# Two transformer blocks on one core: the layers' attention with values in column strips, outputs turned by the matmul, a fourth logits buffer and turns one unit later

## The chip, the core and the metric

The kernel runs on one core of a Trainium2 chip, in fp32 throughout. TensorE does the matmuls and the transposes (called turns here) and writes to PSUM; VectorE, ScalarE and GpSimd work on SBUF and, the first two, on PSUM; DMA queues bring the weights. The engines run side by side and wait for each other on semaphores. The metric is the time of one execution on the device in microseconds. The profile is of one such execution.

## The reference

The program computes a first block (two gated feed-forward networks around a mixer of three attentions) and then a second block of two layers on 256 tokens of width 1024. The change lies in the attention of those two layers: a causal latent attention of 8 heads (MLA) and a sparse attention of 8 heads with three branches (compressed, selected, window), whose branches are gated and summed. With 256 tokens all four 64-token blocks are selected.

```python
# mla_mixer, per block of 128 queries
s = (einsum(qn, k_nope) + einsum(qr, k_rope)) * scale
p = masked_softmax(s, kpos <= qpos)
o = einsum('bhqk,bkhd->bqhd', p, v)                      # 8 heads of 64

# nsa_mixer, per block of 128 queries
p_c = masked_softmax(qi.kc - slopes * (t - c_end), c_end <= t);  o_c = p_c.vc
p_s = masked_softmax(qi.kg - slopes * dist, mask_s);             o_s = p_s.vg
p_w = masked_softmax(qi.kw - slopes * dist, mask_w);             o_w = p_w.vw
return gi[..., 0:1] * o_c + gi[..., 1:2] * o_s + gi[..., 2:3] * o_w

# second_block, per layer
mix = concatenate([o_a, o_b], axis=-1) @ w_out[l]
x = layer_norm(DEEPNORM_ALPHA * x + mix, ln1_g[l], ln1_b[l])
```

## The kernel before

Each engine has its own program, written out in order; nothing reorders it but the semaphores. The attention of a layer is a list of 26 units, `UNITS_2`. A unit is one step of softmax attention on one block of 128 queries (a tile; there are two): K is the compressed branch of all 8 heads, S (selected), W (window) and M (MLA) are two heads each. Tile 0 has 128 keys, one block of keys; tile 1 has 256, two blocks. Before, the list began with the K units of both tiles, then came S0, W0, S1, W1, S2, W2, S3, W3, M0 to M3 of tile 0, and the same of tile 1. The function `attend` stands once on each of three engines and walks this list in steps, each engine with several units in hand:

- TensorE, step j: scores of unit j (L1190, into one of two PSUM banks; it waits until the logits of unit j-2 are out of it), turns of unit j-2 (L1206, the probabilities transposed block by block, so that keys stand on the partitions), values of unit j-3 (L1232).
- VectorE, step j: logits of unit j (L2357 adds the bias or mask and takes the row's maximum, L2360 turns its sign), `mid` of unit j-1 where the unit has one (K only), and `output` of unit j-3: reciprocal of the row sum (L2403), the gate (L2413), and the scaling of the values out of PSUM into the rows `O1` (L2419 adds to what is there, L2421 writes).
- ScalarE, step j: the copy of the turned probabilities of unit j-2 out of PSUM (L1702, into one of two buffers), then the exponentials of unit j (L1692), with the row sums as a side result.

The logits have three buffers in turn, `lbuf`. In the first steps TensorE also does four pieces of a matmul for the memory's values (L1538, `between`). Values put the probabilities (128 queries as columns) on the stationary side and stream 64 columns of values; the output has queries on the partitions.

The finished rows `O1` are then turned by TensorE, eight transposes for each tile (L1116, batches `E_O`), and copied by ScalarE into `XT` (L1603, L1609, L1610), the operand of the output product `shared_product` (L844). That product is made of seven smaller ones by a Strassen scheme; the first four need only tile 0 of `XT`, the others wait for sums of `XT` which VectorE makes after its attention.

The cross-attention further on in each layer (`UNITS_X`, kind X, 256 keys) uses the same `attend`. Its units have a `mid` (L2378, L2382) that scales the probabilities by the reciprocal of their sum ahead of the turn, its values (L1221) come out already turned, and ScalarE copies them to `XT` (L1711 to L1714). TensorE's matmuls of 32 output columns at L1493 (the compression of keys) go to four strips of 32 partitions in turn.

## Time and profile before

| what | value |
|---|---|
| median of the runs before | 1696.79 us (1696.77 to 1696.97, 3 runs) |
| the profiled execution's time | 1696.81 us |
| its span in the profile | 1694.9 us |
| TensorE busy | 98% of the span |
| VectorE busy | 72% |
| ScalarE busy | 21% |
| mean granted clock of TensorE | 0.998 of full speed |

The span runs from the first to the last instruction; 1.9 us of the time lie around it. An fp32 matmul stands in the trace as two instructions, a transpose as one. The duration of a matmul group is longer than its share of the engine's time, since matmuls overlap: the distance from one group's start to the next one's is what it takes of the engine, and the end of its duration is when its result is there. The same holds, by less, for VectorE.

### The profile page before, as it was taken

The numbers are of one execution on the slowest core, as the hardware profiler recorded it, in microseconds if no ns is written. First come the engines' busy times: TensorE is split into PE (matmuls) and PEld (weight loads), VectorE is DVE, ScalarE is ACT, GpSimd is POOL, SyncE is SP. The second block draws the span as 40 slices with busy tenths as digits, with TensorE's granted clock in tenths as the row PEclk, the third lists the DMA queues.
The fourth block names the chain that finished last, engine by engine and source line by source line (L and its number), as shares of the span: only waits on it lengthen the run. The fifth ranks groups of instructions, "written<-read, shape, count | busy, mean of one in ns | idle before, by whom it ended". The sixth has DMA issues, their size and how long they took to land.

```text
span 1694.9 us, 22817 instructions
## 1 busy us (share of the span) xinstructions
PE 1665.5 (98%) x8726; PEld 1281.4 (76%) x8726; DVE 1223.2 (72%) x2230; ACT 352.5 (21%) x893; POOL 212.7 (13%) x139
## 2 busy tenths in 40 slices
PE   7999999999999999999999999999999999999998
PEld 6887488877847886477784969994687767699953
DVE  6777467976787777573376778996844685789995
ACT  2111000034511111112270212220012531222210
POOL 1222211121021212211001000002120000000021
PEclk9999999999999999999999999999999999999999
DMA  9685454524176555346513536444447206265440
GB/s 320 194 230 177 146 199 162 175 80 149 51 232 213 160 164 184 124 145 178 207 51 131 155 125 194 156 170 153 158 121 252 100 1 224 71 226 177 150 173 25
DMA packets 163755, 267.07 MB, mean 158 GB/s; under 512 B 4279, under 2 KB 106477, under 8 KB 163519
## 3 DMA queue, kind: packets, MB, share of 16 engines
q1 hardware_dynamic: 157902, 248.66, 43.8%
q0 software_dynamic: 5008, 15.91, 3.3%
q8 instruction: 70, 1.15, 0.3%
q10 hardware_dynamic: 736, 1.05, 0.3%
q14 instruction: 39, 0.31, 0.1%
HBM read 262.52 MB, written 2.03 MB: 156 GB/s over the span
## 4 chain that ended last, share of the span: by engine, by line
PE 90%; DVE 5%; DVEq 2%; issue 1%; ACT 1%; DMA 1%; SPq 0%; ACTq 0%
PE psum L1017 19%; PE psum L886 16%; PE psum L1065 13%; PE psum L952 12%; PE psum L844 7%; PE psum L1275 4%; PE psum L1481 3%; PE psum L1538 3%; PE psum L1190 3%; PE psum L1116 3%; PE psum L1232 2%; PE psum L825 2%; PE psum L1104 2%; PE psum L1206 1%; PE psum L1221 1%
## 5 line engine op out<-in xcount | busy, mean ns | idle before, releaser
L695 POOL TENSOR_TENSOR work<-ring,work 128x1024 f32<-128x1024 f32 (+2 forms) x59 | 147.4, 2499 | 791.5 <-DVE work L2199 791.5
L2191 DVE TENSOR_TENSOR work<-ring 128x1024 f32<-128x1024 f32 (+2 forms) x102 | 122.0, 1196 | 83.3 <-PE psum L1065 74.3
L1065 PE MATMUL psum<-ring,work 128*128 128x512 f32 x352 | 160.8, 592 | 0.0
L2195 DVE TENSOR_TENSOR ring<-ring 128x1024 f32<-128x1024 f32 (+2 forms) x104 | 131.7, 1267 | 7.7
L2199 DVE TENSOR_TENSOR work<-ring 128x1024 f32<-128x1024 f32 (+2 forms) x102 | 122.6, 1202 | 7.6
L1065 PEld LDWEIGHTS psum<-ring,work 128*128 128x128 f32 x352 | 66.4, 190 | 81.1 <-issue 79.9
L1065 PE MATMUL psum<-work 128*128 128x512 f32 x264 | 122.5, 592 | 0.0
L1017 PE MATMUL psum<-x_t,work 128*128 128x128 f32 x832 | 101.4, 275 | 0.0
L1017 PE MATMUL psum<-work,ring 128*128 128x128 f32 x832 | 101.4, 275 | 0.0
L1017 PE MATMUL psum<-x_t,ring 128*128 128x128 f32 x832 | 97.4, 275 | 1.6 <-ACT x_t L1610 1.6
L1017 PEld LDWEIGHTS psum<-x_t,work 128*128 128x128 f32 x832 | 97.1, 192 | 0.0
L1017 PEld LDWEIGHTS psum<-work,ring 128*128 128x128 f32 x832 | 97.1, 192 | 0.0
L1017 PEld LDWEIGHTS psum<-x_t,ring 128*128 128x128 f32 x832 | 95.0, 192 | 2.4 <-issue 2.4
L1065 PEld LDWEIGHTS psum<-work 128*128 128x128 f32 x264 | 49.7, 190 | 62.0 <-issue 60.3
L2823 DVE SCALAR_TENSOR_TENSOR work<-work 128x254 f32<-128x254 f32 (+1 forms) x176 | 83.5, 526 | 3.3
L886 PE MATMUL psum<-ring,work 128*128 128x256 f32 x352 | 83.2, 379 | 0.0
L886 PE MATMUL psum<-ring,x_t 128*128 128x256 f32 x352 | 81.7, 386 | 1.5 <-DMA ring<-in_ffn_w_gate_dram 1.3
L886 PE MATMUL psum<-work,x_t 128*128 128x256 f32 x352 | 82.9, 379 | 0.0
L1190 PE MATMUL psum<-work 128*128 128x256 f32 (+2 forms) x384 | 79.5, 338 | 0.3 <-DVE stat L2360 0.3
L886 PEld LDWEIGHTS psum<-ring,x_t 128*128 128x128 f32 x352 | 67.9, 194 | 12.2 <-DMA ring<-in_ffn_w_gate_dram 2.4
L1692 ACT ACTIVATE work<-work,stat 128x256 f32<-128x256 f32 (+1 forms) x136 | 61.6, 453 | 66.5 <-DVE stat L2360 65.6
L886 PEld LDWEIGHTS psum<-ring,work 128*128 128x128 f32 x352 | 66.9, 190 | 9.1
(304 smaller groups left out, 2865.6 us busy)
## 6 DMA issues: line engine op xcount, KB each, us to landing
ring<-in_ffn_w_up_dram SPq DMA_DIRECT2D x66, 1024.0 KB, 7.9
ring<-in_w_in_dram SPq DMA_DIRECT2D x21, 2048.0 KB, 7.9
ring<-in_ffn_w_down_dram SPq DMA_DIRECT2D x20, 2048.0 KB, 7.8
ring<-in_ffn_w_gate_dram SPq DMA_DIRECT2D x22, 1024.0 KB, 5.7
ring<-in_xa_wkv_dram SPq DMA_DIRECT2D x8, 2048.0 KB, 9.5
ring<-in_w_out_dram SPq DMA_DIRECT2D x6, 2048.0 KB, 10.9
ring<-in_xa_wq_dram SPq DMA_DIRECT2D x4, 2048.0 KB, 7.9
ring<-in_xa_wo_dram SPq DMA_DIRECT2D x4, 2048.0 KB, 11.3
```

Of the source, the lines that this page charges most:

```text
L695: nc.gpsimd.tensor_tensor(t4, quarters(n, chunks, pitch)[2], t2, ALU.subtract).then_inc(fourth_ready, 1)
L844: last = mm(share_bank(p), acts[p][:, q, :], rhs[:, i, :], start=(q == 0), stop=(q == KD // 2 - 1))
L886: last = mm(corners(j)[p], acts[p][:, i, :], rhs[:, i, :], start=(i == 0), stop=(i == KD // 2 - 1))
L952: last = mm(row_corners(j)[p][:, 0:pitch // 2], acts[p][:, i, :], rhs[:, i, :], start=(i == 0), stop=(i == KD // 2 - 1))
L1017: last = mm(corners(j)[p][:, c * P:(c + 1) * P], weights[:, i, c * P:(c + 1) * P], acts[p][:, i, :], start=(i == 0), stop=(i == KD // 2 - 1))
L1065: last = mm(sums[p], acts[p][:, q, :], rhs[:, i, :], start=(q == 0), stop=(q == KF // 2 - 1))
L1190: last = mm(PS[:, o:o + x["keys"]], q, k[:, 0:x["keys"]], start=(c == 0), stop=(c == len(pairs) - 1))
L1275: last = mm(row_corners(q + 1)[p], acts_of_gates[p][:, i, :], rhs[:, i, :], start=(i == 0), stop=(i == KD // 2 - 1))
L2191: v.tensor_tensor(t3, b22, b12, ALU.subtract)
L2195: v.tensor_tensor(b12, b12, b11, ALU.subtract)
L2199: v.tensor_tensor(t2, b22, b12, ALU.subtract).then_inc(forms_ready, 1)
L2823: last = v.scalar_tensor_tensor(dst, UP[:, q, 0:T - t], CWT[:, 2 - t, k:k + 1], dst, ALU.mult, ALU.add)
```

## The change

In both layers' attention, and there alone:

- The list of units is by tile: K, then S and W, then M of tile 0; then the same of tile 1.
- S, W, M and K now have a `mid`: VectorE scales the probabilities by the reciprocal of their sum, for K, S and W times the gate, ahead of the turn. `output` is gone for these kinds.
- Values put 64 columns of values on the stationary side and stream 128 columns of turned probabilities. The output is turned: head dimensions on the partitions, the unit's two heads on partitions 0 to 63 and 64 to 127 (two column strips). S and W have no values step of their own apart from W's, which does both; M works in pairs likewise. K's values go first, on all 128 partitions in four matmuls of 128 columns; S and W add to them in the same PSUM bank. M uses the other bank.
- ScalarE copies a whole bank of four heads' pairs to `XT` at the end of a tile's W units and of its M units (`turned_rows_out`). The rows `O1`, their turns and the copies of these (`E_O`, `turn_mixed`, `turned_rows`) are gone; `shared_product` waits for the units instead.
- `lbuf` has four buffers, the fourth in the space of `O1`.
- `attend` gets a distance `ahead`, 3 here and 2 elsewhere: turns and copies of unit j-3 and values of unit j-4 stand in step j, `mid` of unit j-2.

```diff
-B_LAYER = 35
-(E_X, E_CQ, E_CW, E_NSA, E_MLA, E_O, E_X1, E_X2) = (61 + x for x in (0, 4, 8, 10, 15, 23, 27, 31))
+B_LAYER = 31
+(E_X, E_CQ, E_CW, E_NSA, E_MLA, E_X1, E_X2) = (61 + x for x in (0, 4, 8, 10, 15, 23, 27))
...
-                wide=kind == "A", mid=kind in "BKX")
+                wide=kind == "A", mid=kind in "BKSWMX")
 
 
 UNITS_1 = [unit("B", h, i) for i in range(TT) for h in range(4)] + \
           [unit("A", h, i) for i in range(TT) for h in range(4)] + \
           [unit("C", h, i) for i in range(TT) for h in range(2)]
-UNITS_2 = [unit("K", 0, i) for i in range(TT)] + \
-          [x for i in range(TT) for x in [unit(k, h, i) for h in range(4) for k in "SW"] + [unit("M", h, i) for h in range(4)]]
+UNITS_2 = [x for i in range(TT) for x in
+           [unit("K", 0, i)] + [unit(k, h, i) for h in range(4) for k in "SW"] + [unit("M", h, i) for h in range(4)]]
+SPARSE_UNITS, TILE_UNITS = 9, 13
+assert len(UNITS_2) == TT * TILE_UNITS
...
+            if x["kind"] == "X":
+                return w(W_L + 512 * (u % 3), 512)
+            return w((W_L, W_L + 512, W_L + 1024, W_O1)[u % 4], 512)
...
+                elif b0 == "O":
+                    pe.wait_ge(unit_done, at(U1 + TILE_UNITS * (1 + c // 2), U2, l))
...
+                def turned_values(j):
+                    x, u = units[j], u0 + j
+                    k = x["kind"]
+                    if k == "K":
+                        if x["tile"]:
+                            pe.wait_ge(unit_done, at(U1 + SPARSE_UNITS, U2, l))
+                        for c in range(4):
+                            last = mm(PO[:, c * P:(c + 1) * P], VBD[:, c // 2, (c % 2) * P:(c % 2 + 1) * P],
+                                      PTS[:, u % 2, (c // 2) * P:(c // 2 + 1) * P], start=(c == 0), stop=False)
+                        last.then_inc(values_ready, 1)
+                        return
+                    if k == "M" and x["tile"] and x["n"] == 1:
+                        pe.wait_ge(unit_done, at(U1 + TILE_UNITS, U2, l))
+                    for t in (j - 1, j):
+                        y = units[t]
+                        o = (512 if k == "M" else 0) + P * y["n"]
+                        for kb in range(y["nk"]):
+                            for s in range(2):
+                                n = s * y["nk"] + kb
+                                last = mm(PO[HD * s:HD * s + HD, o:o + P], values(y, s, kb), PTS[:, (u0 + t) % 2, n * P:(n + 1) * P],
+                                          start=(k == "M" and y["n"] == 0 and kb == 0), stop=(y["kind"] != "S" and y["n"] == 3 and kb == y["nk"] - 1))
+                    last.then_inc(values_ready, 2)
+
                 def value(j):
                     x, u = units[j], u0 + j
+                    k = x["kind"]
+                    if k == "S" or k == "M" and x["n"] % 2 == 0:
+                        return
                     pe.wait_ge(probs_out, at(u + 1, U2, l))
+                    if k in "KWM":
+                        turned_values(j)
+                        return
                     if j >= 2:
...
-                for j in range(n + 3):
+                for j in range(n + ahead + 1):
                     if j in between:
                         between[j]()
                     if j < n:
                         scores(j)
-                    if 0 <= j - 2 < n:
-                        turn(j - 2)
+                    if 0 <= j - ahead < n:
+                        turn(j - ahead)
                     if j in behind_turn:
                         behind_turn[j]()
-                    if 0 <= j - 3:
-                        value(j - 3)
+                    if 0 <= j - ahead - 1:
+                        value(j - ahead - 1)
...
-                def turn_mixed(b0, units, ready, l):
...
-                attend(UNITS_2, U1, l, {1 + 2 * i + h: values_between(i, h) for i in range(TT) for h in range(2)})
+                attend(UNITS_2, U1, l, {1 + 2 * i + h: values_between(i, h) for i in range(TT) for h in range(2)}, ahead=3)
                 pe.wait_ge(group_free, at(H_WV + 2, G_LAYER, l))
-                shared_product(L_OUT, F_LOUT + F_LAYER * l, A_LOUT + A_LAYER * l, E_O, turn_mixed(E_O, U1 + TT + 12, 19, l), l)
+                shared_product(L_OUT, F_LOUT + F_LAYER * l, A_LOUT + A_LAYER * l, "O", lambda i: None, l)
...
+                def turned_rows_out(j):
+                    x, u = units[j], u0 + j
+                    act.wait_ge(values_ready, at(u + 1, U2, l))
+                    i, sparse = x["tile"], x["kind"] == "W"
+                    src = PO[:, 0:512] if sparse else PO[:, 512:1024]
+                    src = src.rearrange("p (k t) -> p k t", k=4)
+                    dst = XT[:, 4:8, i * P:(i + 1) * P] if sparse else XT[:, 0:4, i * P:(i + 1) * P]
+                    if not sparse and i == 0:
+                        copy(dst[:, 0:2, :], src[:, 0:2, :]).then_inc(quarter_out, 1)
+                        copy(dst[:, 2:4, :], src[:, 2:4, :]).then_inc(unit_done, TILE_UNITS - SPARSE_UNITS)
+                    else:
+                        copy(dst, src).then_inc(unit_done, SPARSE_UNITS if sparse else TILE_UNITS - SPARSE_UNITS)
+
                 n = len(units)
-                for j in range(n + 4):
+                for j in range(n + ahead + 2):
                     if j in between:
                         between[j]()
-                    if 0 <= j - 2 < n:
-                        out_of_psum(j - 2)
+                    if 0 <= j - ahead < n:
+                        out_of_psum(j - ahead)
                     if j in behind_copy:
                         behind_copy[j]()
                     if j < n:
                         exps(j)
                     if 0 <= j - 3 < n and units[j - 3]["kind"] == "X":
                         mixed_rows(j - 3)
+                    if 0 <= j - ahead - 1 < n and units[j - ahead - 1]["kind"] in "WM" and units[j - ahead - 1]["n"] == 3:
+                        turned_rows_out(j - ahead - 1)
...
-                    if j >= 3:
-                        dve.wait_ge(probs_turned, at(u - 2, U2, l))
+                    if j > ahead:
+                        dve.wait_ge(probs_turned, at(u - ahead, U2, l))
...
-                        v.tensor_tensor(L3, L3, cmp_ok[:, x["tile"], :, :], ALU.mult).then_inc(mixed_ready, 1)
+                        v.tensor_tensor(L3, L3, cmp_ok[:, x["tile"], :, :], ALU.mult)
                         dr()
                         v.tensor_reduce(SM[:, b4, :], L3, AX.X, ALU.add)
                         dr()
                         v.tensor_scalar(SM[:, b4, :], SM[:, b4, :], 1e-30, None, ALU.max)
+                        dr()
+                        v.reciprocal(RC[:, b4, :], SM[:, b4, :])
+                        dr()
+                        v.tensor_tensor(RC[:, b4, :], RC[:, b4, :], ngate[:, x["tile"], 0::3], ALU.mult)
+                        dr()
+                        v.tensor_tensor(L3, L3, RC[:, b4, :, None].to_broadcast([P, 8, NC]), ALU.mult).then_inc(mixed_ready, 1)
                         return
 
                     v.reciprocal(RC[:, b4, 0:2], SM[:, b4, 0:2])
                     dr()
-                    if x["kind"] == "X":
+                    if x["kind"] in "SW":
+                        c = 3 * 2 * x["n"] + (1 if x["kind"] == "S" else 2)
+                        v.tensor_tensor(RC[:, b4, 0:2], RC[:, b4, 0:2], ngate[:, x["tile"], c:c + 4:3], ALU.mult)
+                        dr()
+                    if x["kind"] in "SWMX":
...
-                    if k == "X":
+                    if k in "KSWMX":
...
-                    if k in "SW":
-                        c = 3 * 2 * n + (1 if k == "S" else 2)
-                        v.tensor_tensor(RC[:, b4, 0:2], RC[:, b4, 0:2], ngate[:, i, c:c + 4:3], ALU.mult)
-                        dr()
                     for s in range(m):
-                        c = {"A": n * HD, "C": 768 + (2 * n + s) * HD, "M": (2 * n + s) * HD}.get(k, 512 + (2 * n + s) * HD)
-                        dst = O1[:, i, c:c + HD]
-                        if k in "SW":
-                            last = v.scalar_tensor_tensor(dst, o[:, s * HD:(s + 1) * HD], RC[:, b4, s:s + 1], dst, ALU.mult, ALU.add)
-                        else:
-                            last = v.tensor_scalar(dst, o[:, s * HD:(s + 1) * HD], RC[:, b4, s:s + 1], None, ALU.mult)
+                        c = {"A": n * HD, "C": 768 + (2 * n + s) * HD}[k]
+                        last = v.tensor_scalar(O1[:, i, c:c + HD], o[:, s * HD:(s + 1) * HD], RC[:, b4, s:s + 1], None, ALU.mult)
...
-                    if 0 <= j - 1 < n and j != mid_first:
-                        mid(j - 1)
+                    if 0 <= j - ahead + 1 < n and j != mid_first:
+                        mid(j - ahead + 1)
...
-                attend(UNITS_2, U1, l)
+                attend(UNITS_2, U1, l, ahead=3)
                 both_tiles()
                 f0, c0 = F_LQ + F_LAYER * l, C_LQ + C_LAYER * l
                 weight_sums(f0, KD, 512)
-                act_sums_of(at(E_O + 4, B_LAYER, l))
+                act_sums_of(at(U1 + len(UNITS_2), U2, l), unit_done)
```

TensorE at the start of a layer's attention, before (30 columns are a K unit's scores, L1538 the memory's values):

```order
L1190 MATMUL psum<-work 128x30 x4
L1538 MATMUL psum<-ring,work 128x512 x4
L1190 MATMUL psum<-work 128x30 x4
L1538 MATMUL psum<-ring,work 128x512 x4
L1190 MATMUL psum<-work 128x128 x2
L1206 MATMUL psum<-ident_fours,work 128x128 x2
```

and now (L1194 for L1190, L1561 for L1538):

```order
L1194 MATMUL psum<-work 128x30 x4
L1561 MATMUL psum<-ring,work 128x512 x4
L1194 MATMUL psum<-work 128x128 x2
L1561 MATMUL psum<-ring,work 128x512 x4
L1194 MATMUL psum<-work 128x128 x2
L1561 MATMUL psum<-ring,work 128x512 x4
```

The second K unit has left this place, units of S and W have moved up, and the first turns stand one piece of memory values later.

TensorE at the end of tile 1 and into the output product, before (L1190 scores, L1206 turns, L1232 values, L1116 turns of the rows, L844 the product):

```order
L1190 MATMUL psum<-work 128x256 x2
L1206 MATMUL psum<-ident_fours,work 128x128 x4
L1232 MATMUL psum<-work 128x64 x4
L1206 MATMUL psum<-ident_fours,work 128x128 x4
L1232 MATMUL psum<-work 128x64 x4
L1206 MATMUL psum<-ident_fours,work 128x128 x4
L1232 MATMUL psum<-work 128x64 x8
L1116 MATMUL psum<-ident_fours,work 128x128 x8
L844 MATMUL psum<-ring,x_t 128x512 x4
L1116 MATMUL psum<-ident_fours,work 128x128 x8
```

and now (L1194 scores, L1210 turns, L1233 values in strips, L848 the product):

```order
L1194 MATMUL psum<-work 128x256 x2
L1210 MATMUL psum<-ident_fours,work 128x128 x4
L1194 MATMUL psum<-work 128x256 x2
L1210 MATMUL psum<-ident_fours,work 128x128 x4
L1233 MATMUL psum<-work 64x128 x8
L1210 MATMUL psum<-ident_fours,work 128x128 x8
L1233 MATMUL psum<-work 64x128 x8
L1210 MATMUL psum<-ident_fours,work 128x128 x4
L1233 MATMUL psum<-work 64x128 x8
L848 MATMUL psum<-ring,x_t 128x512 x8
```

Values stand behind every second unit's turns and are of 64 partitions; the turns of the rows are gone from both places.

VectorE in tile 1, between the logits of one S or W unit and the next, before:

```order
L2360 TENSOR_SCALAR stat<-stat 128x2
L2403 RECIPROCAL stat<-stat 128x2
L2413 TENSOR_TENSOR stat<-stat,work 128x2
L2419 SCALAR_TENSOR_TENSOR work<-psum,stat,work 128x64 x2
L2357 ISA work,stat<-psum,work 128x256
```

and now:

```order
L2397 TENSOR_SCALAR stat<-stat 128x2
L2421 RECIPROCAL stat<-stat 128x2
L2425 TENSOR_TENSOR stat<-stat,work 128x2
L2429 TENSOR_SCALAR work<-work,stat 128x256 x2
L2394 ISA work,stat<-psum,work 128x256
```

The two operations that read 64 columns of values from PSUM have become two on the 256 columns of probabilities in SBUF, for a unit that is turned afterwards.

## Rows read from the trace of the kernel before

**Rows 1.** The page: busy time, share of the span and instructions of an engine.
```profile
PE 1665.5 (98%) x8726; PEld 1281.4 (76%) x8726; DVE 1223.2 (72%) x2230; ACT 352.5 (21%) x893; POOL 212.7 (13%) x139
```

**Rows 2.** Timeline, TensorE, layer 0's attention: start us, us, engine, line, operation [idle].
```profile
831.11 0.97 PE L1190 MATMUL psum<-work 128*128 128x30 f32 x8
...
849.31 0.61 PE L1190 MATMUL psum<-work 128*128 128x128 f32 x4
...
891.98 1.04 PE L1116 MATMUL psum<-ident_fours,work 128*128 128x128 f32 x8
893.15 3.67 PE L844 MATMUL psum<-ring,x_t 128*128 128x512 f32 x8
```

**Rows 3.** Windows: us, each engine's busy time, granted clock, DMA share, GB/s.
```profile
831.10:897.50 66.40, 65.16 (x397) 51.23 (x396) 44.52 (x234) 38.11 (x131) 0.00 (x0) 1.00 0.18 64
```

**Rows 4.** Timeline, VectorE: a unit of tile 0, and one 128-column scaling at 412.87.
```profile
412.87 0.29 DVE L2387 TENSOR_SCALAR work<-work,stat 128x128 f32<-128x128 f32 x1
...
856.77 0.28 DVE L2357 CUSTOM_DVE_ANT_0 work<-psum,work 128x128 f32<-128x128 f32 x1
...
857.42 0.16 DVE L2403 RECIPROCAL stat<-stat 128x2 f32<-128x2 f32 x1
...
857.89 0.48 DVE L2419 SCALAR_TENSOR_TENSOR work<-psum,stat,work 128x64 f32<-128x64 f32 x2
858.28 0.28 DVE L2357 CUSTOM_DVE_ANT_0 work<-psum,work 128x128 f32<-128x128 f32 x1
```

**Rows 5.** Timeline, TensorE, a unit of tile 0: scores, turns, values.
```profile
856.20 0.66 PE L1190 MATMUL psum<-work 128*128 128x128 f32 x4
856.97 0.44 PE L1206 MATMUL psum<-ident_fours,work 128*128 128x128 f32 x2
857.24 0.64 PE L1232 MATMUL psum<-work 128*128 128x64 f32 x4
```

**Rows 6.** Timeline, TensorE, a unit of tile 1 and the next one's scores.
```profile
875.30 1.08 PE L1190 MATMUL psum<-work 128*128 128x256 f32 x4
876.22 0.60 PE L1206 MATMUL psum<-ident_fours,work 128*128 128x128 f32 x4
876.65 1.00 PE L1232 MATMUL psum<-work 128*128 128x64 f32 x8
877.50 1.08 PE L1190 MATMUL psum<-work 128*128 128x256 f32 x4
```

**Rows 7.** Timeline, TensorE, the matmuls on four strips and the line behind them.
```profile
801.82 1.95 PE L1493 MATMUL psum<-ring,work 128*32 128x128 f32 x64
803.70 3.72 PE L1481 MATMUL psum<-work,ring 128*128 128x256 f32 x16
```

**Rows 8.** Timeline, VectorE, layer 0's cross-attention: scaling, next logits, its wait.
```profile
964.09 0.62 DVE L2382 TENSOR_SCALAR work<-work,stat 128x256 f32<-128x256 f32 x2
964.65 0.42 DVE L2357 CUSTOM_DVE_ANT_0 work<-psum,work 128x256 f32<-128x256 f32 x1
...
965.58 0.16 DVE L2378 RECIPROCAL stat<-stat 128x2 f32<-128x2 f32 x1
...
967.19 0.42 DVE L2357 CUSTOM_DVE_ANT_0 work<-psum,work 128x256 f32<-128x256 f32 x1 [0.75 <-PE psum L1190]
```

**Rows 9.** Timeline, TensorE, the same place: turns, then scores.
```profile
964.76 0.66 PE L1206 MATMUL psum<-ident_fours,work 128*128 128x128 f32 x4 [0.15 <-DVE work L2382]
965.26 1.89 PE L1190 MATMUL psum<-work 128*128 128x256 f32 x8
```

**Rows 10.** Timeline, ScalarE, tile 1: exponentials (first of two), copy of turned probabilities.
```profile
871.68 0.51 ACT L1692 ACTIVATE work<-work,stat 128x256 f32<-128x256 f32 x1
...
872.68 0.56 ACT L1702 COPY work<-psum 128x512 f32<-128x512 f32 x1
```

**Rows 11.** Timeline, VectorE, logits of the second K unit, until its `mid` begins.
```profile
837.01 0.27 DVE L2338 MEMSET work<- 128x256 f32 x1 [3.47 <-PE psum L1190]
...
838.27 0.28 DVE L2371 TENSOR_TENSOR work<-work,shared 128x120 f32<-128x120 f32 x1
```

More of the change, by code:

```diff
@@ L219, in at @@
     return value if l is None else value + per * l
-FIRST_QUARTERS = {b: n + 1 for n, b in enumerate((B_N1, B_N2, B_Y, B_N3, E_X, E_O, E_X1, "X", E_X2))}
+FIRST_QUARTERS = {b: n + 1 for n, b in enumerate((B_N1, B_N2, B_Y, B_N3, E_X, "O", E_X1, "X", E_X2))}
 def unit(kind, n, tile):
@@ L1178, in values, with attend @@
                 return KV[:, kb, c:c + HD]
-            def attend(units, u0, l=None, between={}, behind_turn={}):
+            def attend(units, u0, l=None, between={}, behind_turn={}, ahead=2):
                 def scores(j):
@@ L1215, in value @@
                     o = (u % 2) * 512
-                    k = x["kind"]
                     if k == "X":
@@ L1224, in value @@
                         return
-                    dv = P if k == "B" else T if k == "K" else HD
-                    blocks = [(s, kb) for s in range({"B": 1, "K": 2}.get(k, x["subs"])) for kb in range(x["nk"])]
+                    dv = P if k == "B" else HD
+                    blocks = [(s, kb) for s in range({"B": 1}.get(k, x["subs"])) for kb in range(x["nk"])]
                     for n, (s, kb) in enumerate(blocks):
@@ L1438, in turn_tile_of @@
                     return turn
-                def turn_mixed(b0, units, ready, l):
-                    def turn(i):
-                        if i == 0:
-                            pe.wait_ge(unit_done, at(units, U2, l))
-                            turn_rows(b0, O1, None, l, None, [0])
-                        else:
-                            turn_rows(b0, O1, ready, l, None, [1])
-                    return turn
                 project(L_WIN, LWINS, F_LWIN + F_LAYER * l, H_WIN, C_LWIN + C_LAYER * l, A_LWIN + A_LAYER * l, E_X, turn_tile_of(E_X, X, 13, 9, l), l)
@@ L1676, in first_copies, with attend @@
                 hidden(UPS - 1)
-            def attend(units, u0, l=None, between={}, behind_copy={}):
+            def attend(units, u0, l=None, between={}, behind_copy={}, ahead=2):
                 def exps(j):
@@ L1936, in memory_values @@
                     last.then_inc(group_free, groups)
-                attend(UNITS_2, U1, l, {5: lambda: memory_values(0, (1, 3), 2)})
-                turned_rows(E_O, XT, l)
+                attend(UNITS_2, U1, l, {5: lambda: memory_values(0, (1, 3), 2)}, ahead=3)
                 rstd_tiles(15, l)
@@ L2320, in bias_of, with attend @@
                 return zero_bias[:, 0:x["keys"]]
-            def attend(units, u0, l=None, between={}, mid_first=None):
+            def attend(units, u0, l=None, between={}, mid_first=None, ahead=2):
                 def logits(j):
```

12 lines of the change are left out of this document (1 added, 11 removed).

## Prediction

> **What bounds the kernel now.** I read the busy shares first. TensorE is busy for 98% of the span [rows 1], so time is won or lost on its path. Both layers' attention takes 62 us from its first score matmul to the first matmul of the output product (831.11 to 893.15 in layer 0 [rows 2]; layer 1 repeats it). The granted clock there is 1.00, which is 2.4 GHz [rows 3]. Then I read the stage engine by engine, since its limits differ. With one key block (tile 0) the VectorE starts a unit every 1.51 us without a gap [rows 4] and TensorE waits: its turns stand 0.77 us behind scores that need 0.43 [rows 5]. With two key blocks (tile 1) TensorE is the bound: scores 0.92, turns 0.43, values 0.85, 2.20 us a unit with no idle [rows 6].
>
> So the change must be judged by what VectorE and TensorE will do to each other. I number the units of a layer 0 to 25 in their new order (K 0, S and W 1 to 8, M 9 to 12; K 13, S and W 14 to 21, M 22 to 25). In step j TensorE does scores j, turns j-3, values j-4; VectorE does logits j, then the scaling of probabilities j-2.
>
> **Removed from TensorE.** An fp32 matmul is two instructions. A turn of 128 columns is one, at 0.107 us (four in 0.43 [rows 6]). Values used to load 128 columns of probabilities to move 64 of values: eight instructions in 0.85. Turned, the output is 64 partitions wide, and two heads stand in two column strips. The trace has one place with strips: 64 instructions on four strips took 1.88 us from their first to the next line's first [rows 7], where one after the other would be 64 x 0.107 = 6.8. So strips do overlap. At a quarter of 0.107 each they would be 1.71; the 0.17 over I take as the price of leaving strips, and half as much again, an estimate, for entering them: 0.25. A pair of units is then 16 x 0.107 / 2 + 0.25 = 1.11 us in tile 1 (before: 1.70) and 0.68 in tile 0 (before 0.86). The lower bound is without 0.25; the upper is no overlap, 1.96 and 1.11.
> The Trainium skill, "TensorEngine Tiling (Array Packing)", Key Properties, says that a change of the tiling mode drains the engine; that is the 0.25 by which these rows exceed a quarter, and without the rule a pair would be 0.86. The sum below does not rest on it.
> Also gone: 16 turns of the finished rows in two eights, 8 x 0.107 = 0.86 each, plus 0.3 of waiting behind the first (891.98 to 893.15 [rows 2]).
>
> **Moved to VectorE.** The output scaling out of PSUM (two instructions, 0.39 [rows 4]) becomes a scaling of the probabilities ahead of the turn. The cross-attention already does that: two instructions on 256 columns take 0.56 from their start to the next one's [rows 8]. For 128 columns one lasts 0.29 rather than 0.35 [rows 4, 8], so I take 0.28 - 0.07 = 0.21 each, 0.42. Reciprocal and gate stay at 0.47 [rows 4]. A VectorE step of an S or W unit is then 0.65 + 0.47 + 0.42 = 1.54 in tile 0 (before 1.51) and, with logits of 0.93 [rows 8], 0.93 + 0.47 + 0.56 = 1.96 in tile 1 (before 1.79 by the same rows). An M unit has no gate: 1.30 and 1.73. So the VectorE gains nothing; it gets slower.
>
> **Added: a wait in a ring.** Turns j-3 now wait for scaling j-3, which VectorE does at the end of its step j-1. Behind those turns in TensorE's queue stand values j-4 and scores j+1, and for scores j+1 VectorE waits at the start of its step j+1. Meanwhile VectorE has only step j to do. The cross-attention shows this ring: TensorE's turns at 964.76 waited for the scaling, the scores went at 965.26 behind them, and VectorE stood 0.75 us until 967.19 [rows 8, 9].
> Price of the ring, from the end of step j-1 to the start of step j+1, where values fall into it (every second step): scaling to turn 0.11 (964.65 to 964.76), four turns after a wait 0.50, values 1.11, scores to logits 1.08 + 0.04 [rows 6, 8, 9]: 2.84 in tile 1. In tile 0: 0.11 + 0.27 + 0.68 + 0.70 = 1.76 [rows 5]. Two units therefore take one VectorE step plus the ring: **4.80 in tile 1** (TensorE alone 3.81, VectorE alone 3.92; before 4.40) and **3.30 in tile 0** (VectorE alone 3.08; before 3.02). ScalarE is not in it: two exponentials and a copy are 1.0 + 0.56 [rows 10] per unit.
>
> **Sum for one layer**, from the first score matmul.
> - Scores of unit 4 came at 849.31 - 831.11 = 18.20 [rows 2]. Until there the second K unit's scores and turns and the first one's values now fall away (8 + 2 + 8 instructions) and the scores of unit 3 come in (4): 18.20 - 14 x 0.107 = 16.7. Logits 0.70 later, 0.65, scaling 0.89: step 5 of VectorE at 18.9.
> - Three pairs of tile 0: 9.9, step 11 at 28.8.
> - Past K 13, which no longer hides under the memory values: step 13 is 1.30 + 0.11 + 0.27 + 0.68 + 1.01 = 3.4 later (K scores last 0.97 [rows 2]); step 15 after K logits 1.26 [rows 11] + 0.65 + 0.11 + 0.27 + 0.68 + 1.12 = 4.1; step 17 after 0.93, the K scaling and the same 2.18. That scaling is six small operations of 0.24 to 0.36, an estimate of 1.8 from these rows: 4.9. K values 0.86 stand in the next step, 2.4. Step 18 at 43.6.
> - Three pairs of tile 1: 14.4, step 24 at 58.0; step 25 at 59.7.
> - The end: ScalarE holds two buffers of turned probabilities, so its copy for unit 22 waits for values 20 and 21, and the exponentials of 25 stand behind that copy. 0.11 + 0.50 + 1.11 and 0.16 of matmul latency, copy 0.6, exponentials 1.0, strips' copy 0.56, copy for unit 23 0.56, its values 1.3, copies for 24 and 25 1.2, last values 1.2: 8.3. The output product begins at 68.0.
> Before it was 62.04, and 0.86 more for the second eight turns: 62.9. **Each layer loses 5.1 us, both 10.2.** What follows (the output product's sums on VectorE, weight loads) hangs on these ends and shifts with them. The profiled execution took 1696.8 us for a span of 1694.9, as the median of the runs; 1696.8 + 10.2 = **1707.0**.
> Bounds: strips without 0.25 make every pair and the end shorter, 12 times up to 0.25, save that tile 0 stops at VectorE's 3.08: 2.7 less a layer, 1701.6. The upper one adds 0.07 in each of these twelve places, as turns after a wait do (0.50 for 0.43 [rows 6, 9]), and as much again for the K scaling and the end together, 1.7 a layer: 1710.4.
>
> **Rivals.**
> 1. *The ring does not close* (TensorE reaches the turns after the scaling anyway); VectorE's own steps then set the pace. From step 5: 6 x 1.54 + 2 x 1.30 + (1.26 + 0.65) + (0.93 + 0.65) + (0.93 + 1.8) + 8 x 1.96 + 1.73 = 35.5, step 25 at 54.4; with the end of 8.3, 62.7: no change, **1696.4**. For it: turns one unit further from their scaling than in the cross-attention. Against it: the 0.75 us of rows 8, and a ring worked out at 2.84 where it would have to be 1.96.
> 2. *TensorE's sum decides in tile 1*: faster. Six pairs at 3.81 for 4.40 give 3.5, the removed turns 2.0: 5.5 a layer, **1686**. Its point: the scaling must be done when TensorE comes to the turn. In a step without values TensorE takes 0.92 + 0.43 + 0.92 = 2.27 from one score start to the end of the next; scores to logits and scaling to turn take 1.23 of that, so logits and scaling would have to fit into 1.04. For it speaks TensorE's 98%; against it the 1.96 above.
> 3. *Strips do not overlap with two heads*: the change does not do what it says. Values cost 1.96 and 1.11 a pair: 6 x 0.86 + 6 x 0.43 = 7.7 more a layer, **1722**. Against it rows 7; for it, that four strips of 32 columns are not two of 64.
> The Trainium skill, "TensorE: Matmul & The Clock Gate", Part 3, has weight loads overlap running matmuls only in another row group; all strips here share theirs, which by that rule is rival 3 at least, but rows 7 speak against it.
>
> **How the numbers follow.** The forecast has 0.68 (its own range 1701 to 1711), rival 1 0.15, rival 2 0.08, rival 3 0.09. About 0.2% (3.4 us) is what a measurement of this kernel can tell from no change. Slower: 0.68 and 0.09, less 0.02 for a low end that comes out within it: 0.75; the same 0.17; faster 0.08. To leave out no more than 2 in 10 the range must reach rival 1: 1696 to 1712.
>
> **What would show it.** The ring: in tile 1 VectorE idles about 0.9 us in every second step, released by score matmuls, and TensorE's turns wait for the scaling; score starts of two units 4.8 us apart. The strips: 16 value instructions in about 0.86 to 1.1 us. The end: 8 us from the last logits to the output product, with ScalarE's copies between. It is wrong if TensorE has no idle time in tile 1 or if the scaling takes under 0.4 us; a granted clock below 1.00 in these gaps would add to it.

## The result and the profile after

| | before | changed |
|---|---|---|
| median of the runs | 1696.78 us | 1708.74 us (1708.42 to 1709.93, 4 runs) |
| ratio to before | | 1.0071, 95% interval 1.0059 to 1.0082 |
| span of the profiled execution | 1694.9 us | 1707.0 us |
| layer 0, first score matmul to output product | 62.04, with 0.86 more for the second eight turns 62.9 | 68.33 us |

The change makes the kernel slower by 12.0 us. The first look is at the page: the busy shares, and the chain that ended last by engine.

```profile
PE 1657.1 (97%) x8710; PEld 1261.4 (74%) x8710; DVE 1224.6 (72%) x2230; ACT 350.3 (21%) x893; POOL 212.7 (12%) x139
...
PE 74%; DVE 17%; DVEq 5%; issue 2%; ACT 1%; DMA 0%; SPq 0%; ACTq 0%
```

The same line of the chain from the page of the kernel before:

```profile
PE 90%; DVE 5%; DVEq 2%; issue 1%; ACT 1%; DMA 1%; SPq 0%; ACTq 0%
```

TensorE has 8.4 us less to do than in [rows 1] and the program still ends 12.1 later. VectorE's busy time is the same within 1.4 us. So time was not added as work. VectorE now holds 17% of the chain, where it held 5%, but that does not measure the loss: some 190 of the 210 us that it gained there lie outside the two attentions, in the stages behind each of them, and the kernel with values first, shown below, is 8.8 us faster with the same 17%. The window of layer 0's attention, which answers to [rows 3], and the waits of TensorE by what they waited for, say where it is:

```profile
831.30:899.60 68.30, 56.70 (x381) 39.27 (x379) 44.27 (x233) 37.35 (x131) 0.00 (x0) 1.00 0.18 63
```

```profile
PE psum L1210 <- DVE work L2429: 15.1, 22, 1.0
...
PE psum L1233 <- ACT work L1725: 3.7, 4, 1.2
PE psum L1210 <- DVE work L2418: 3.4, 2, 1.7
...
PE psum L1069 <- DVE work L2818: 0.8, 2, 0.4
```

TensorE idles 11.6 us (68.30 - 56.70), where [rows 3] had 1.24. Its work fell by 5.0 us (62.9 less 1.24, to 56.70) and its idle time rose by 10.4: together +5.4 a layer. The three lines of L1210 and L1233 are waits in the attention, 22.2 us over both layers. Of these, 18.5 stand at the turns (L1210): 15.1 in 22 waits for the scaling of S, W and M units (L2429) and 3.4 in two waits for that of K 13 (L2418). The rest are waits of the values for ScalarE's copy.

Now one place, tile 1: TensorE's timeline over a pair of units (answers to [rows 6]), then VectorE's.

```profile
877.54 0.66 PE L1210 MATMUL psum<-ident_fours,work 128*128 128x128 f32 x4 [0.81 <-DVE work L2429]
878.13 1.09 PE L1233 MATMUL psum<-work 128*64 128x128 f32 x16
879.15 1.13 PE L1194 MATMUL psum<-work 128*128 128x256 f32 x4
880.12 0.60 PE L1210 MATMUL psum<-ident_fours,work 128*128 128x128 f32 x4
880.56 1.03 PE L1194 MATMUL psum<-work 128*128 128x256 f32 x4
882.39 0.66 PE L1210 MATMUL psum<-ident_fours,work 128*128 128x128 f32 x4 [0.81 <-DVE work L2429]
```

```profile
875.47 0.42 DVE L2394 CUSTOM_DVE_ANT_0 work<-psum,work 128x256 f32<-128x256 f32 x1 [0.53 <-PE psum L1194]
...
876.87 0.61 DVE L2429 TENSOR_SCALAR work<-work,stat 128x256 f32<-128x256 f32 x2
877.40 0.42 DVE L2394 CUSTOM_DVE_ANT_0 work<-psum,work 128x256 f32<-128x256 f32 x1
...
880.32 0.42 DVE L2394 CUSTOM_DVE_ANT_0 work<-psum,work 128x256 f32<-128x256 f32 x1 [0.91 <-PE psum L1194]
```

Read them together as one loop. The scaling of a unit ends at about 877.40, where the next logits begin. TensorE had waited 0.81 us for it and starts the turns at 877.54; values follow at 878.13, the next scores at 879.15; VectorE had been idle 0.91 us for these scores and starts logits at 880.32. Each engine waits for the other once in every two units: 882.39 - 877.54 = 4.85 us a pair, where before had 4.40.

The end of layer 0's attention on TensorE, with two waits for ScalarE's copies, answers to the lower lines of [rows 2]:

```profile
896.23 1.09 PE L1233 MATMUL psum<-work 128*64 128x128 f32 x16 [1.12 <-ACT work L1725]
...
898.58 1.09 PE L1233 MATMUL psum<-work 128*64 128x128 f32 x16 [0.68 <-ACT work L1725]
899.61 7.13 PE L848 MATMUL psum<-ring,x_t 128*128 128x512 f32 x16
```

### The profile page after: what moved, and what is told of

It is laid out like the page before. It is cut to its first block, busy times and chain, and to the rows that moved or that the text cites. A ratio compares the mean times of both kernels' runs of the same rounds, so it can differ in the third digit from the quotient of the medians.

```text
span 1707.0 us, 22745 instructions
## 1 busy us (share of the span) xinstructions
PE 1657.1 (97%) x8710; PEld 1261.4 (74%) x8710; DVE 1224.6 (72%) x2230; ACT 350.3 (21%) x893; POOL 212.7 (12%) x139
## 4 chain that ended last, share of the span: by engine, by line
PE 74%; DVE 17%; DVEq 5%; issue 2%; ACT 1%; DMA 0%; SPq 0%; ACTq 0%
PE psum L890 16%; PE psum L1069 12%; PE psum L956 11%; PE psum L848 7%; PE psum L1021 4%; PE psum L1307 3%; PE psum L1504 3%; PE psum L1561 3%; DVE work L2856 3%; PE psum L1120 3%; PE psum L1194 2%; DVE ring L2232 2%; PE psum L829 2%; DVE work L2236 2%; DVEq L2229 2%
## 5 line engine op out<-in xcount | busy, mean ns | idle before, releaser
L1069 PE MATMUL psum<-ring,work 128*128 128x512 f32 x352 | 161.1, 593 | 0.8 <-DVE work L2818 0.8
L1069 PEld LDWEIGHTS psum<-ring,work 128*128 128x128 f32 x352 | 66.3, 190 | 82.4 <-issue 79.9
L1069 PE MATMUL psum<-work 128*128 128x512 f32 x264 | 122.5, 592 | 0.0
L1069 PEld LDWEIGHTS psum<-work 128*128 128x128 f32 x264 | 49.7, 190 | 62.0 <-issue 60.0
L1194 PE MATMUL psum<-work 128*128 128x256 f32 (+2 forms) x384 | 79.2, 337 | 0.3 <-DVE stat L2397 0.3
```

The costliest lines, as they stand in the source:

```text
L1069: last = mm(sums[p], acts[p][:, q, :], rhs[:, i, :], start=(q == 0), stop=(q == KF // 2 - 1))
L1194: last = mm(PS[:, o:o + x["keys"]], q, k[:, 0:x["keys"]], start=(c == 0), stop=(c == len(pairs) - 1))
```

## The experiments

My theory: a ring of scaling, turns, values, scores and logits sets the pace; the values stand in it only because TensorE's queue has them between turns and scores. Rivals: TensorE's or VectorE's own work sets it, the new order of units costs the time, or ScalarE's two buffers of turned probabilities do. Line numbers differ by a few between the kernels.

**Values ahead of the turns.** One member taken out of the ring, with no work taken away:

```diff
+                    if ahead == 3 and 0 <= j - ahead - 1:
+                        value(j - ahead - 1)
                     if 0 <= j - ahead < n:
                         turn(j - ahead)
...
-                    if 0 <= j - ahead - 1:
+                    if ahead == 2 and 0 <= j - ahead - 1:
                         value(j - ahead - 1)
```

> The changed kernel with one swap in TensorE's loop: in step j the values of unit j-4 stand ahead of the turns of unit j-3, not behind them. All the work is the same. Ring theory: the values now run while TensorE would wait for the scaling, so the ring is 0.11 + 0.50 + 1.12 = 1.73 us in tile 1, below VectorE's step of 1.96, and VectorE's own steps set the pace: pairs of tile 1 go from 4.85 to about 3.95, of tile 0 from 3.38 to about 3.1, 5 to 6 us a layer less: 1696 to 1699 us. If TensorE's own work (values in strips, with entering and leaving) were what costs, its order would not matter: 1708 to 1709.

Measured: 1699.95 us, ratio to before 1.0022 (1.0012 to 1.0031). Of the 12.0 us, 8.8 are gone by order alone; the time still lies 1 us above the expected 1696 to 1699. The trace of this kernel, TensorE in tile 1:

```profile
874.40 1.09 PE L1233 MATMUL psum<-work 128*64 128x128 f32 x16
...
878.26 1.09 PE L1233 MATMUL psum<-work 128*64 128x128 f32 x16
879.28 0.66 PE L1210 MATMUL psum<-ident_fours,work 128*128 128x128 f32 x4
879.77 1.03 PE L1194 MATMUL psum<-work 128*128 128x256 f32 x4
880.99 0.66 PE L1210 MATMUL psum<-ident_fours,work 128*128 128x128 f32 x4 [0.18 <-DVE work L2431]
881.48 1.03 PE L1194 MATMUL psum<-work 128*128 128x256 f32 x4
882.44 1.09 PE L1233 MATMUL psum<-work 128*64 128x128 f32 x16
```

The same instructions; the wait of 0.81 is now 0.18, and this pair takes 4.18 (878.26 to 882.44). The one ahead of it takes 3.86 (874.40 to 878.26), as does the one behind.

**Values twice.** The opposite: the member that the theory blames is made longer, each matmul of the strips' values issued a second time into the same sums.

```diff
-                                last = mm(PO[HD * s:HD * s + HD, o:o + P], values(y, s, kb), PTS[:, (u0 + t) % 2, n * P:(n + 1) * P],
...
+                                mm(PO[HD * s:HD * s + HD, o:o + P], values(y, s, kb), pt,
...
+                                n_again.append((s, kb, y, o, pt))
+                    for s, kb, y, o, pt in n_again:
+                        last = mm(PO[HD * s:HD * s + HD, o:o + P], values(y, s, kb), pt,
...
```

> The changed kernel with every matmul of the values in strips issued twice, the second time into the same sums, so that the values of those units come out doubled: 1.02 us more per pair of tile 1 on TensorE, 0.59 per pair of tile 0, less what the second pass saves by being in the strips' mode already. TensorE waits 0.8 us a pair there, so a rival that sees TensorE's work and its waits apart has the added work swallowed by the waits to the largest part: less than +4 us in all, up to 1712. Ring theory (the values stand between the turns and the next scores, so their whole time is added to every pair): 8 pairs by 0.86 and some 4 by 0.43 in each layer, +7.7 a layer, some 1724 us.

Measured: 1725.83 us, +17.1. (A layer has six pairs of each tile, not 8 and 4; 6 x 0.86 and 6 x 0.43 give the 7.7 expected.) The wait in front of the turns did not swallow any of it:

```profile
879.75 0.66 PE L1210 MATMUL psum<-ident_fours,work 128*128 128x128 f32 x4 [0.67 <-DVE work L2435]
880.34 1.09 PE L1235 MATMUL psum<-work 128*64 128x128 f32 x16
881.26 1.04 PE L1239 MATMUL psum<-work 128*64 128x128 f32 x16
882.23 1.13 PE L1194 MATMUL psum<-work 128*128 128x256 f32 x4
...
885.48 0.66 PE L1210 MATMUL psum<-ident_fours,work 128*128 128x128 f32 x4 [0.81 <-DVE work L2435]
```

TensorE has 0.87 us more to do in the pair (878.13 to 879.15 became 880.34 to 882.23), still waits 0.81 at its end, and the pair takes 5.73, 0.88 more than 4.85. Waiting time into which added work does not fit is the mark of a ring.

**No scaling.** VectorE's member is taken out: the scaling of S, W and M is left out, so the softmax's division and the gates are missing from these outputs.

```diff
+                    if x["kind"] == "M":
+                        v.reciprocal(RC[:, b4, 0:2], SM[:, b4, 0:2]).then_inc(mixed_ready, 1)
+                        return
...
-                        v.tensor_tensor(RC[:, b4, 0:2], RC[:, b4, 0:2], ngate[:, x["tile"], c:c + 4:3], ALU.mult)
-                        dr()
-                    if x["kind"] in "SWMX":
+                        v.tensor_tensor(RC[:, b4, 0:2], RC[:, b4, 0:2], ngate[:, x["tile"], c:c + 4:3], ALU.mult).then_inc(mixed_ready, 1)
+                        return
+                    if x["kind"] == "X":
```

> The changed kernel without the scaling of the probabilities of S, W and M units (reciprocal and gate stay; the output lacks the softmax's division and the gates there). VectorE's step falls by 0.56 in tile 1 and 0.42 in tile 0. Ring theory: a pair is one VectorE step plus the ring, so it falls by one scaling, not two: 4.85 to 4.3 in tile 1, 3.38 to 2.95 in tile 0, with the end some 5 to 6 us a layer: 1697 to 1699. If VectorE's sum set the pace, a pair would fall by two scalings until TensorE's 3.81 in tile 1 and 2.3 in tile 0 bind: some 9 to 10 us a layer, 1689 to 1691. If the scaling were not on the path: 1708 to 1709.

Measured: 1697.15 us, ratio 1.0001 (0.9991 to 1.0010). TensorE's turns in tile 0 of layer 1, then one place of tile 1 of layer 0 on both engines:

```profile
1332.53 0.44 PE L1210 MATMUL psum<-ident_fours,work 128*128 128x128 f32 x2 [0.49 <-DVE stat L2428]
...
1335.35 0.44 PE L1210 MATMUL psum<-ident_fours,work 128*128 128x128 f32 x2 [0.49 <-DVE stat L2428]
```

```profile
877.63 0.16 DVE L2428 TENSOR_TENSOR stat<-stat,work 128x2 f32<-128x2 f32 x1
877.77 0.42 DVE L2394 CUSTOM_DVE_ANT_0 work<-psum,work 128x256 f32<-128x256 f32 x1
```

```profile
877.85 0.66 PE L1210 MATMUL psum<-ident_fours,work 128*128 128x128 f32 x4
```

In tile 0 a pair falls from 3.38 to 2.82, by 0.56, nearer to one scaling (0.42) than to two (0.84), and TensorE still waits 0.49 for VectorE, now for the gate (L2428): the ring has one VectorE step. In tile 1 the pair falls by 0.69 to 4.16 (values at 874.27, 878.43 and 882.59), where two scalings are 1.1. There the turns still start right behind the gate, but TensorE shows no wait any more, so tile 1 alone could not tell the ring from TensorE's own work.

**Turns one unit earlier again**, with the strips and the fourth buffer kept: `ahead=2` in the layers' `attend` of all three engines.

> The changed kernel with its strips and four logits buffers, but with the turns of a pair two units behind the scores again, as in the kernel before. Ring theory: with two units the turns wait for a scaling that VectorE does only behind the logits of the step itself, so the ring is another one, of the same members: within 4 us of 1708.7 either way. Rival (the cost comes from the turns' place one unit later, and the strips alone are a gain): 1700 or less.

Measured: 1708.59 us, ratio 1.0069 (1.0054 to 1.0084). The pair is again 4.85 and the wait 0.81:

```profile
876.45 0.65 PE L1210 MATMUL psum<-ident_fours,work 128*128 128x128 f32 x4 [0.81 <-DVE work L2429]
...
881.30 0.66 PE L1210 MATMUL psum<-ident_fours,work 128*128 128x128 f32 x4 [0.81 <-DVE work L2429]
```

The distance of the turns alone, which the change set one unit further, neither costs nor gives anything: moved together on all engines, it is another ring with the same members.

**The kernel before with the new order of units**, and the one count of units that follows from it:

```diff
-UNITS_2 = [unit("K", 0, i) for i in range(TT)] + \
-          [x for i in range(TT) for x in [unit(k, h, i) for h in range(4) for k in "SW"] + [unit("M", h, i) for h in range(4)]]
+UNITS_2 = [x for i in range(TT) for x in
+           [unit("K", 0, i)] + [unit(k, h, i) for h in range(4) for k in "SW"] + [unit("M", h, i) for h in range(4)]]
...
-                shared_product(L_OUT, F_LOUT + F_LAYER * l, A_LOUT + A_LAYER * l, E_O, turn_mixed(E_O, U1 + TT + 12, 19, l), l)
+                shared_product(L_OUT, F_LOUT + F_LAYER * l, A_LOUT + A_LAYER * l, E_O, turn_mixed(E_O, U1 + 13, 19, l), l)
```

> The kernel before with the new order of units alone (K, S, W, M of tile 0, then of tile 1). Theory: the second K unit leaves the memory values' cover, with 3.3 us of VectorE work that now counts, and two S or W units of 1.5 us take its place there: nearly even, 0 to +1 us a layer, 1696.5 to 1699. Rival: the move of K is the larger part of the loss, +4 us a layer or more, 1704 and above.

Measured: 1698.21 us, ratio 1.0007 (0.9998 to 1.0017): within the measurement. In the kernel before, the move of K 13 is no large part; in the changed kernel no run undoes it alone.

**A third buffer of turned probabilities** in the changed kernel, so that ScalarE's copy waits one unit less:

```diff
-                    if j >= 2:
-                        act.wait_ge(values_ready, at(u - 1, U2, l))
+                    if j >= ahead:
+                        act.wait_ge(values_ready, at(u + 1 - ahead, U2, l))
...
```

> The changed kernel with three buffers for the turned probabilities in the layers' attention instead of two, so that ScalarE's copy of an S-placed unit no longer waits for the values of the pair before. Theory: in the steady state ScalarE is not in the ring, so pairs stay at 4.85 and 3.38; at the end the exponentials of the last unit come some 1.2 us earlier, of which about 1 shows: 1 us a layer, 1706 to 1707.5. Rival: ScalarE's copy is part of what holds the pairs up; then pairs get shorter and it is below 1703.

Measured: 1707.34 us, ratio 1.0063 (1.0048 to 1.0079). The interval overlaps that of the changed kernel, so the times alone leave open what this gains. In its trace layer 0 takes 67.24 us (832.85 to 900.09) for 68.33, and the wait of 1.12 for ScalarE is gone: the expected 1 us a layer, in this layer. It excludes ScalarE's buffers as the main cause.

**Values first and the third buffer together.** The two edits above in one kernel.

> The changed kernel with the strips' values of TensorE's step ahead of its turns, and with a third buffer of turned probabilities. Ring theory: the first alone gave 1699.95; what is left are the waits on ScalarE's copy at the end of each layer's attention (1.40 and 0.73 us there), of which a third buffer takes some 1 us a layer: 1697.5 to 1699. Rival (the copy's waits cover other work that is late anyway, as the third buffer on its own gave 1707.34 for 1708.74): 1699 to 1700.5.

Measured: 1700.59 us, ratio 1.0021 (1.0011 to 1.0030). A miss: no gain over values first. The waits at the end stayed at 1.38 and 0.73. ScalarE's own timeline there shows why:

```profile
889.23 0.49 ACT L1718 ACTIVATE work<-work,stat 128x256 f32<-128x256 f32 x1
889.63 0.19 ACT L1718 ACTIVATION_READ_ACCUMULATOR work<-work,stat 128x1 f32 x1
889.72 0.57 ACT L1754 COPY x_t<-psum 128x512 f32<-128x512 f32 x1
890.19 0.59 ACT L1729 COPY work<-psum 128x512 f32<-128x512 f32 x1
```

The copy for which TensorE waits (L1729) stood behind the last exponentials and behind the strips' copy (L1754), which the output product needs only 4 us later, at 894.70. It was its place in the queue and not a buffer that was late.

**The gate folded into the scaling**, on top of these two: the gate becomes the scaling's second scalar.

```diff
-                        v.tensor_tensor(RC[:, b4, 0:2], RC[:, b4, 0:2], ngate[:, x["tile"], c:c + 4:3], ALU.mult)
-                        dr()
+                        for s in range(2):
+                            last = v.tensor_scalar(L[:, s * n:(s + 1) * n], L[:, s * n:(s + 1) * n], RC[:, b4, s:s + 1],
+                                                   ngate[:, x["tile"], c + 3 * s:c + 3 * s + 1], ALU.mult, ALU.mult)
...
```

> As the kernel with values first and a third buffer, and the gate of a head no longer multiplied into the reciprocal by an instruction of its own, but given to the scaling instruction as its second scalar: VectorE's step gets shorter by the gate instruction and the stall behind it, 0.23 us. Theory (with the ring open, VectorE's work sets the pairs, 4.05 us of tile 1 and 3.05 of tile 0): the pairs fall to some 3.9, where TensorE's work sets them, and to some 2.7; with 8 pairs and 4 pairs of either kind that is 2 to 3 us a layer, 1691 to 1694. Rival (an instruction with two scalars is slower than one with one by as much as the gate takes, or another wait takes its place): 1697 or more.

Measured: 1698.43 us, ratio 1.0010 (1.0001 to 1.0020). A miss. It started from a kernel that was itself 2 us above what was expected of it, and the fold gave 2.2 us (from 1700.59) where 4 to 6 were expected. VectorE's two instructions with two scalars:

```profile
871.76 0.74 DVE L2430 TENSOR_SCALAR work<-work,stat 128x256 f32<-128x256 f32 x2
872.41 0.42 DVE L2398 CUSTOM_DVE_ANT_0 work<-psum,work 128x256 f32<-128x256 f32 x1
...
874.22 0.42 DVE L2398 CUSTOM_DVE_ANT_0 work<-psum,work 128x256 f32<-128x256 f32 x1
```

They last 0.74 where those with one took 0.61, so half of the gate's 0.24 comes back: a step is 1.81 (872.41 to 874.22) where values first had 1.93. TensorE's clock at the end of layer 0's attention cost time too; its timeline, then the granted clock in windows (length, busy time, clock, DMA share, GB/s):

```profile
887.92 0.66 PE L1211 MATMUL psum<-ident_fours,work 128*128 128x128 f32 x4 [0.60 <-DVE work L2436]
889.94 1.97 PE L1234 MATMUL psum<-work 128*64 128x128 f32 x16 [1.36 <-ACT work L1729]
891.84 1.70 PE L1211 MATMUL psum<-ident_fours,work 128*128 128x128 f32 x8
894.22 1.09 PE L1234 MATMUL psum<-work 128*64 128x128 f32 x16 [0.68 <-ACT work L1729]
```

```profile
888.00:890.00 2.00, 0.64 (x6) 0.93 0.03 8
890.00:892.00 2.00, 2.00 (x17) 0.50 0.00 0
892.00:894.00 2.00, 1.55 (x8) 0.71 0.00 0
```

Behind two waits of 0.60 and 1.36 us the granted clock fell to 0.50, the 1.2 GHz level: the same 16 matmuls last 1.97 here and 1.09 two lines below. That is no reason for the small gain: the kernel without the fold lost the clock likewise, at the end of layer 1, and the fold gives much the same, 2.4 us, between the two kernels below, whose waits there are at most 0.65.

**Both ends of the attention, with all of the above.** The memory's values are copied behind the turned probabilities, the strips' sums behind the copy for which TensorE waits, and the last two units' turns go ahead of the values of the pair before:

```diff
-                    if 0 <= j - ahead < n:
+                    if 0 <= j - ahead < n and (ahead == 2 or j != n + 2):
                         turn(j - ahead)
+                    if ahead == 3 and j == n + 1:
+                        turn(n - 1)
...
                         out_of_psum(j - ahead)
+                    if ahead == 3 and j == n:
+                        turned_rows_out(n - 5)
...
-                attend(UNITS_2, U1, l, {5: lambda: memory_values(0, (1, 3), 2)}, ahead=3)
+                attend(UNITS_2, U1, l, {}, {5: lambda: memory_values(0, (1, 3), 2)}, ahead=3)
```

> The kernel with values first, a third buffer and the gate folded into the scaling, with its waits on ScalarE at both ends of a layer's attention taken out of the way: the two copies of the memory's values behind the copy of the turned probabilities at the start, the copy of the strips' finished sums behind it at the end, and the last two units' turns ahead of the values of the pair before. These waits were 1.10, 1.36 and 0.68 us in layer 0; behind the last two the granted clock fell to the lower level for some 3 us, which made 0.88 us more of the same 16 matmuls and 0.6 of 8 turns. Theory: some 0.5 to 1 us a layer at the start, 1 to 1.5 at the end, and the clock stays up: 1698.4 less 3 to 5, so 1693 to 1695.5, faster than the kernel before. Rival (VectorE's pairs, not TensorE's waits, set both ends): 1697 or more.

Measured: **1693.91 us** (1693.44 to 1694.37), ratio 0.9981 (0.9972 to 0.9991): faster than the kernel before by 3.2 us, and so than both kernels. Its end of layer 0's attention:

```profile
888.89 0.66 PE L1211 MATMUL psum<-ident_fours,work 128*128 128x128 f32 x4 [0.48 <-DVE work L2442]
889.47 1.53 PE L1235 MATMUL psum<-work 128*64 128x128 f32 x24
891.31 0.66 PE L1235 MATMUL psum<-work 128*64 128x128 f32 x8 [0.30 <-ACT work L1733]
891.89 7.13 PE L849 MATMUL psum<-ring,x_t 128*128 128x512 f32 x16
```

One wait of 0.30 for ScalarE is left of 1.36 and 0.68, and the granted clock is 1.00 throughout. The three edits at the ends were made together; what each gives was not separated.

**The same ends without the folded gate:**

> The same edits at both ends of the attention, without the folded gate (values first and a third buffer as before). Theory: 1700.6 less 3 to 5 us, 1695.5 to 1697.5, level with the kernel before; what the other kernel is below it is the folded gate's part, 0.12 us for each of 16 scalings in a layer, some 1 to 2 us in all. Rival (the ends are set by VectorE): 1699 or more.

Measured: 1696.30 us, ratio 0.9996 (0.9987 to 1.0005), level with the kernel before. So the ends give 4.3 us (from 1700.59), and the folded gate 2.4 (to 1693.91), a little above the 1 to 2 expected.

## Why the prediction held, and where its terms were off

The forecast was 1707.0 and its own range 1701 to 1711; the median is 1708.74, the span grew by 12.1 us where the sum had 10.2.

**The ring** is there, as predicted: shown by taking values out of it (-8.8), doubling them (+17.1) and taking the scaling out (-11.6; the pairs of tile 0 are what shows the ring there). Its size, by the rows of tile 1 above: scaling to turn 0.14 (predicted 0.11), turns 0.59 (0.50), values 1.02 (1.11), scores to logits 1.17 (1.12): 2.92 for 2.84; VectorE's step 1.93 for 1.96.

**VectorE's steps**, in us from the first score matmul of layer 0 (831.28):

| mark | predicted | measured |
|---|---|---|
| logits of step 5 | 18.9 | 18.87 |
| step 11, three pairs of tile 0 | 28.8 | 29.01 |
| step 18, past K 13 | 43.6 | 44.19 |
| step 24, three pairs of tile 1 | 58.0 | 58.74 |
| step 25 | 59.7 | 60.44 |
| output product | 68.0 | 68.33 |

A pair of tile 0 was 3.38 for 3.30, one of tile 1 4.85 for 4.80, the passage of K 13 15.18 for 14.8; the end 7.9 for 8.3 gave half of it back, which is luck. Layer 0 lost 5.4 where the sum had 5.1.

**Terms that missed.** First, the price of entering and leaving strips was put as a lump of 0.25 into the values. Of that, 0.17 was read from [rows 7] and the rest estimated. The values themselves take 1.02, 0.16 more than half of one after the other, and part of the price is in the neighbours: the turns ahead of the values take 0.59 where other turns after a wait take 0.50, and the scores behind 0.97 where those of [rows 6] take 0.92. Together this is 0.30 for 0.25. Second, the sum let the rest of the program shift with the attention at no price. Layer 1's attention lost 5.15 (from the first score matmul to the same late part of the output product: 1312.19 to 1392.34 before, 1318.49 to 1403.79 now; 5.4 by this measure in layer 0 too), so 1.5 of the 12.1 us lie outside the two attentions. Of these, 0.17 stand ahead of layer 0's. Nearly all of the rest is added at one place in each layer, where the down projection now waits for VectorE's sums (L1069, a wait of 0.4): there the program falls back from 5.61 us behind the kernel before to 6.30 in layer 0, and from 11.45 to 12.11 in layer 1. Why these sums come later was not settled; the kernel with values first has the same two waits.

**Rival 1** (VectorE's steps set the pace, 1696.4) is close to what the kernel becomes when the ring is opened: with values first VectorE steps every 1.93 and waits for scores once in four steps, 0.24, so pairs of 3.86 and 4.18 take turns. It came to 1699.95, above the rival's price, as its end still had the waits for ScalarE; with the ends changed as well, and a third buffer, it is 1696.30. **Rival 2** never came near: TensorE waits in every pair. **Rival 3** is wrong: 16 matmuls on two strips take 1.02 us, one after the other they would be 16 x 0.107 = 1.71. The rule behind it, of the Trainium skill, "TensorE: Matmul & The Clock Gate", Part 3, that weight loads overlap running matmuls only in another row group, does not hold in these rows: both strips use all rows, and the 16 weight loads, busy for 0.85 us, run within the 1.02 of the matmuls.

## What to carry to other kernels

Where two engines wait for each other in turn, neither one's busy time tells the pace: follow one unit around the loop and add up what stands in the queue between its steps; then move out of the loop whatever does not belong to it, which here is worth 8.8 us by order alone. Test such a loop by making one member longer: if the wait next to it does not shrink, it is a loop. At the end of a pipeline look at the queue of the engine that only copies: what stands ahead of the copy that is waited for sets the last few microseconds.

## What the runs showed of the hardware that I had not expected

- The changed attention has TensorE idle for 17% of its time in layer 0, in pieces of up to 1.7 us, and the granted clock stayed at 1.00 there in the profiled execution. The same waits did not always leave it there. With a third buffer alone, the clock fell in layer 1 behind a wait of 1.70 us (0.67 from 1360 to 1365 us, and the eight matmuls of K 13's values, L1222 below, took 1.86), and stayed at 1.00 behind the same wait in layer 0 (1.06 for these eight). The kernel with the folded gate lost the clock at the end of layer 0, and values first with the third buffer lost it at the end of layer 1, where the last 16 matmuls also took 1.97. Runs of values first went from 1698.85 us at a mean granted clock of 0.998 to 1704.22 at 0.994; all eleven runs of the kernel with both ends changed and the gate folded, whose longest wait in layer 0's attention is 0.84, lie within 0.93 us at 0.998 or 0.999. The Trainium skill, "TensorE: Matmul & The Clock Gate", Part 1, has the clock at half rate by default and released by activity; the row with 0.50 above agrees on the level.

```profile
1358.46 0.44 PE L1211 MATMUL psum<-ident_fours,work 128*128 128x128 f32 x2 [1.70 <-DVE work L2420]
...
1361.67 1.86 PE L1222 MATMUL psum<-work 128*128 128x128 f32 x8
```

- VectorE's multiplication by two per-row scalars on 256 fp32 columns costs 0.06 us an instruction more than by one (0.74 to 0.61 for two). The gate instruction that was folded into them took 0.24 from its start to the next one's.
- Two heads in two column strips overlap for most of their time: 0.064 us a matmul instruction (1.02 / 16) where one alone takes 0.107 and half of that would be 0.054.
